# Products of constant tables in TensorE's pauses, in a kernel of two transformer blocks

### What does this kernel compute?

```python
def first_block(...):
    h = concatenate([meta, x])
    for l in range(2):
        h = h + 0.5 * swiglu(rmsnorm(h, norm_gains[l, 0]), ...)
        h = h + mixer(rmsnorm(h, norm_gains[l, 1]), w_in[l], ...)
        h = h + 0.5 * swiglu(rmsnorm(h, norm_gains[l, 2]), ...)
    return rmsnorm(h, final_norm)[:, N_META:]

def second_block(x, ...):
    for i in range(2):
        m = short_conv_mixer(x, ...) if i == 0 else dsa_mixer(x, ...)
        x = layer_norm(DEEPNORM_ALPHA * x + m, ln1_g[i], ln1_b[i])
        f = hier_moe(x, ...)          # top group, then 2 of its 8 experts
        x = layer_norm(DEEPNORM_ALPHA * x + f, ln2_g[i], ln2_b[i])
    return x
```

### What was edited?

A function `fill(b, n)` puts n products of two constant tables (`mean_d`, 128x128, and the first 256 columns of the table itself, float32) into bank b, and nobody reads the results. It is called with 13 in each of two mixers, 19 at the convolution, 7 in three of four layer norms, 8 in attention, and 6 and 15 in each of two router stages: 116 products in all. Nothing else is changed.

```diff
--- before.py
+++ after.py
@@ -616,10 +616,16 @@
                 if k == KD - 1:
                     st.done(ins, bank_full[reader][b])
 
+            def fill(b, n):
+
+                claim(b)
+                for _ in range(n):
+                    nc.tensor.matmul(bank[b][:, 0:SEQ], const("mean_d"), CST[:, 0:SEQ], start=True, stop=True)
+
             def rms_norm(squares=SQ, n=T):
                 column_means(7, "mean_d", rows(squares, n), "act")
 
-            def layer_norm(b, order=range(KD)):
+            def layer_norm(b, order=range(KD), fills=7):
 
                 claim(b)
                 for i, k in enumerate(order):
@@ -629,6 +635,7 @@
                 st.done(ins, bank_full["dve"][b])
                 held[b] = "dve"
                 column_means(b + 1, "mean_d", rows(SQ, SEQ), "act")
+                fill(b + 2, fills)
 
             def ffn(l, j):
 
@@ -690,6 +697,7 @@
 
                 plan_ = WOVEN[l]
                 units, nq = plan_.units, plan_.n
+                fill(2, 13)
                 st.need(zn_ready, KD)
                 gates = gate_quarters(nq)
                 v = cols_of(("in3", l), 304)
@@ -912,6 +920,7 @@
                 products(2, "act", "act", [[(bank[2][:, 0:ROW], small("rel", 32), const("onehot", 32))]])
 
             def convolution():
+                fill(2, 19)
                 st.need(x_tile, KD)
                 for k in range(KD):
                     for q, e in ((1, "act"), (2, "dve"), (0, "dve")):
@@ -950,6 +959,7 @@
                 products(1, "act", None, [[(bank[1][:, 0:SEQ], const("mean64"), LG2[:, 1, :])]])
                 st.need(d2p)
                 turns(2, "act", "act", [(bank[2][:, t * P:(t + 1) * P], CKN[:, t * P:(t + 1) * P]) for t in range(2)])
+                fill(7, 8)
                 st.need(xl_ready)
                 for q in range(8):
                     split_products(3 + q % 4, "act", pairs(SQ, XN, KD, SEQ))
@@ -1031,6 +1041,7 @@
                           [(bank[4 + q][:, kk * P:(kk + 1) * P],
                             X2[:, (q % 2) * 4 + kk, q // 2 * P:(q // 2 + 1) * P]) for kk in range(4)])
 
+                fill(1, 6)
                 st.need(d2p)
                 B = bank[1]
                 products(1, "dve", "dve",
@@ -1124,6 +1135,7 @@
                         if not (peeled and u == 0):
                             put(b - 1, (u - 1) % GROUP, peeled and u == 1)
 
+                fill(4, 15)
                 group(0)
                 n = own_and_more(pe, l, group)
                 down(GROUP * n - 1, GROUP - 1, n - 1)
@@ -1146,7 +1158,7 @@
             attention()
             layer_norm(4)
             experts(1)
-            layer_norm(4, SUM_ORDER)
+            layer_norm(4, SUM_ORDER, 0)
 
 
         @block.scalar
```

### What does the profiler show before the change?

One profiled execution on the slowest core, in us unless ns is written; L12 is line 12 of the kernel. 1 busy time (PEld: TensorE's weight loads), 2 busy tenths in 40 slices (PEclk: granted clock), 3 DMA queues, 4 the chain that ended last, 5 costly groups with the idle time before them and its releaser, 6 DMA issues.

```text
span 2730.7 us, 47823 instructions
## 1 busy us (share of the span) xinstructions
PE 2502.7 (92%) x19338; PEld 2067.9 (76%) x19338; DVE 1054.1 (39%) x2380; ACT 887.7 (33%) x1488; POOL 1057.9 (39%) x437
## 2 busy tenths in 40 slices
PE   7999999999999989999987899999888779999997
PEld 7998878999999887899987555555577675555554
DVE  3413734543442283544074332322226443232323
ACT  4434423444443353344432122121124522122121
POOL 6874523788788463578773000000034320000000
PEclk9999979999999999999998999999988989999999
DMA  7545512454554532355565899999853149999996
GB/s 240 176 149 142 170 32 93 155 177 155 178 186 149 135 139 76 108 170 166 178 165 214 326 422 421 421 421 421 358 173 117 36 198 407 421 421 421 421 421 255
DMA packets 287884, 644.09 MB, mean 236 GB/s; under 512 B 35584, under 2 KB 209792, under 8 KB 238336
## 3 DMA queue, kind: packets, MB, share of 16 engines
q1 hardware_dynamic: 284672, 635.79, 62.9%
q10 hardware_dynamic: 2176, 3.15, 0.5%
q0 software_dynamic: 896, 3.15, 0.4%
HBM read 637.85 MB, written 4.19 MB: 235 GB/s over the span
## 4 chain that ended last, share of the span: by engine, by line
PE 77%; DMA 10%; DVE 9%; ACT 2%; issue 1%; SPq 0%; POOL 0%; DVEq 0%; ACTq 0%
PE bank L582 39%; DMA wring<-in_exp_w 10%; PE bank L1110 7%; PE bank L1088 6%; PE bank L546 5%; PE bank L681 4%; PE bank L1121 3%; PE bank L1067 3%; PE bank L1080 3%; PE bank L615 1%; PE bank L759 1%; DVE ARENA L1973 1%; PE bank L834 1%; DVE XN_rounded L1570 1%; PE bank L556 1%
## 5 line engine op out<-in xcount | busy, mean ns | idle before, releaser
L2030 POOL TENSOR_TENSOR wring_rounded<-wring,wring_rounded 128x1024 fp32r<-128x1024 f32 (+1 forms) x400 | 1029.7, 2587 | 564.0 <-ACT wring_rounded L1181 563.5
L582 PE MATMUL bank<-SQ_rounded,wring_rounded 128*128 128x272 f32 (+1 forms) x3968 | 744.7, 288 | 28.7 <-POOL wring_rounded L2030 17.7
L582 PEld LDWEIGHTS bank<-SQ_rounded,wring_rounded 128*128 128x128 f32 x3968 | 624.4, 190 | 32.0 <-POOL wring_rounded L2030 13.7
L582 PE MATMUL bank<-XN_rounded,wring_rounded 128*128 128x272 f32 (+1 forms) x1984 | 569.4, 287 | 0.0
L1181 ACT ACTIVATE wring_rounded<-wring 128x1024 fp32r<-128x1024 f32 (+1 forms) x400 | 441.7, 1106 | 353.3 <-PE bank L582 346.8
L582 PE MATMUL bank<-ARENA_rounded,wring_rounded 128*128 128x272 f32 (+1 forms) x3456 | 434.8, 288 | 13.3 <-DVE ARENA L1737 4.2
L582 PEld LDWEIGHTS bank<-ARENA_rounded,wring_rounded 128*128 128x128 f32 x3456 | 430.1, 191 | 17.3 <-DVE ARENA L1737 4.4
L582 PEld LDWEIGHTS bank<-XN_rounded,wring_rounded 128*128 128x128 f32 x1984 | 377.0, 190 | 0.2
L1470 ACT ACTIVATE ARENA<-bank 128x512 f32<-128x512 f32 x128 | 76.4, 597 | 671.8 <-PE bank L1110 671.8
L1110 PE MATMUL bank<-wring,ARENA 128*32 128x512 f32 x2048 | 246.2, 598 | 40.4 <-DVE ARENA L1973 30.3
L1088 PE MATMUL bank<-ARENA 64*128 64x256 f32 x2048 | 255.7, 389 | 1.6 <-ACT ARENA L1462 1.6
(11 more groups left out here) (241 smaller groups left out, 2321.2 us busy)
## 6 DMA issues: line engine op xcount, KB each, us to landing
wring<-in_exp_w SPq DMA_DIRECT2D x256, 1024.0 KB, 17.9
ARENA<-in_exp_w SPq DMA_DIRECT2D x128, 1024.0 KB, 16.5
wring<-in_ffn_w_gate SPq DMA_DIRECT2D x44, 1024.0 KB, 5.5
wring<-in_ffn_w_up SPq DMA_DIRECT2D x44, 1024.0 KB, 8.1
wring<-in_ffn_w_down SPq DMA_DIRECT2D x32, 1408.0 KB, 6.2
wring<-in_w_in SPq DMA_DIRECT2D x14, 2048.0 KB, 7.9
wring<-in_conv_w_in SPq DMA_DIRECT2D x24, 512.0 KB, 5.4
wring<-in_attn_w_in SPq DMA_DIRECT2D x5, 2048.0 KB, 7.7
```

The source lines that it names most:

```text
L582: ins = nc.tensor.matmul(o, rounded(a_[:, k, cols]), rounded(x), start=(start and k == 0 and j == 0), stop=(stop and k == len(tiles) - 1 a ...
L2030: st.done(nc.gpsimd.tensor_tensor(rounded(low), low, part(high), ALU.subtract), wl_ready)
```

### How fast was the old version?

| what | value |
|---|---|
| time, median of 3 runs | 2732.22 us (2731.74 to 2734.68) |
| the profiled execution's own time | 2732.64 us |
| its span | 2730.7 us |
| mean granted clock of TensorE | 0.963 |
| TensorE matmul, busy | 2502.7 us (92%) |
| TensorE weight load, busy | 2067.9 us (76%) |
| VectorE / ScalarE / GpSimd, busy | 1054.1 / 887.7 / 1057.9 us |
| TensorE's share of the chain that ended last | 77% |
| VectorE's and DMA's share of it | 9% and 10% |

### Faster or slower?

New time over old: 0.9948, so faster.

The changed kernel takes 2717.74 us (median of 5 runs, 2714.32 to 2722.23) where the kernel before takes 2732.22 us in runs beside it. The ratio is 0.9948, 95% interval 0.9933 to 0.9962: 14.5 us less. The execution that was profiled is the quickest of the five, 2714.32 us with a span of 2712.4 us, so its trace shows 18.3 us less than the trace of before.

A forecast was written before the change was run, and what follows sets the result against it. TensorE was taken to set the pace, slowed by low clock after pauses. Gains of 4 (mixers), 1.6 (convolution), 11.8 (routers) and 4 (attention) made 21 us, less one for overrun: 2712 us, range 2704 to 2723.

The forecast's parts named there:

- That the low clock behind the pauses is the loss, and that filled pauses remove it: TensorE's pauses leave clocks of 0.50 to 0.60 behind; products holding 2.4 GHz let following work run at full rate.
- the products just fit: Thirteen need 5.9 us in the mixer's 5.9; seven, six, fifteen need 3.2, 2.7, 6.8 in 3.56, 3.02, 6.79.
- one microsecond off for overrun: A little overrun, place not named, takes one back from the 21 us gain.
- Gains of 4 us in the mixers, 1.6 at the convolution and 4 in attention: 2 us for each of two mixers, 1.6 at the convolution, 2 us for each of two pauses in attention.
- Routers 11.8 us: Two router stages, 5.9 us each: 2.5 from the logits, 1.2 from the counting product, 2.2 from the first gather.
- the predicted 1.2 and 2.2: In each router, the counting product gains 1.2 of its 2.40 us, the first gather 2.2 of its 5.91.
- the whole expert stage moves forward with its start: Router gains lie ahead of the first expert block, whose weights already wait, so the whole expert stage starts earlier.
- The way to slower: Clock falls under router's narrow products; six and fifteen overrun by 2.4 and 6.7 us; 2742 us. Slower by over 0.2%: 0.04.

The follow-up runs named there:

- second pair: Changed kernel and kernel before, both unaltered, traced and timed once more: 2719.27 us beside 2734.43 us, ratio 0.9947.
- a program that is alike up to there: The change with its products in the two mixers and at the convolution only, none in norms, routers and attention: 2731.55 us, ratio 0.9991 to the kernel before.

### Why was the prediction right, and which term was too large?

The main cause of the measured gain is TensorE's clock. In the kernel before, the clock stood at 0.5 to 0.6, all or most of the time at its lower level of 1.2 GHz, in the first microseconds of work behind the pauses. With products in the pauses it stands at 1.00 there, behind the logits' pause for the first 3 us only, and the seven sections of the trace that lie behind the pauses (first products of both mixers, convolution, both routers, two of attention) take 206.2 us in place of 224.9 (204.6 and 222.4 in a second pair of traces). With the same 116 products cut to eight columns, the clock was down to 0.64 and 0.62 again behind the second mixer's and the convolution's pause and to 0.50 at the start of the first gather, those sections took 223.4 us, and the time was 2731.3 us: no gain. Those narrow products left 2.0 to 2.6 us of most pauses idle, but in front of the gathers only 0.4, so there the low clock is not explained by an idle TensorE.

- **That the low clock behind the pauses is the loss, and that filled pauses remove it: right.** It works pause by pause. With products in mixers and convolution alone the mixers' first products took 14.5 us each (16.3 and 17.5 before) and the routers stayed at 28.0 and 28.1 us; with products in norms and routers alone it was the other way round (mixers 16.5 and 16.0 us, routers 24.2 and 23.5).
- **That the products just fit: right but for one.** TensorE's remaining waits are 0.2 to 0.6 us at mixers, convolution and routers. In attention eight products ran partly at the low clock and ended about 1 us after the weights were ready. The sum had taken one microsecond off for overrun, without saying where.
- **Gains of 4 us in the mixers, 1.6 at the convolution and 4 in attention: right in size, attention partly by luck.** The first pair of traces gives 4.9, 1.6 and 4.2 us, the second 3.6, 1.4 and 5.7. The prediction gave 2 us to each of two pauses in attention. The first products behind the first of them gave 1.5 us (1.3 in the second pair), and the work behind the second gave 1.1 us (1.0) with its overrun taken off. The rest, 1.7 us (3.4), came in between, in products with nothing added among them: that piece took 27.63 us in the kernel before and 25.96 and 24.27 in the two traces of the changed one. In the variant with more products between the logits, whose attention has the same products, it took 27.63 us, so this part is not a steady gain.
- **Routers 11.8 us: too large.** They gave 8.0 us (7.1 in the second pair). The part that missed is the logits. The prediction took 2.5 us for them; they went from 7.07 us to 6.11 and 6.23 in the two routers, which is 0.9 each (from 6.42 and 7.08 to 6.23 in the second pair). The clock held for the first 3 us and then fell to 0.50 while the logits still ran. At full clock they took 4.96 us in the kernel with products in norms and routers only, so 2.1 was the most to be had. With products 128 columns wide put between them they ended after 5.3 us at a clock of 1.00, which made each router 0.8 to 1.0 us shorter. In the first router the counting product and the gather gave 1.1 and 2.1 us, near the predicted 1.2 and 2.2.
- **That the whole expert stage moves forward with its start: right.** From the end of the gather to the start of attention it took 477.6 us before and 479.0 in the changed kernel (477.6 and 477.5 in the second pair); in the second stage, to the end of the kernel, 484.8 and 485.2 (484.9 and 484.8).
- **The way to slower**, a clock that falls under the router's narrow products and added products behind it that run at half clock and overrun: its first half happened in the changed kernel, its second did not in the routers. The clock fell under the logits, but the six and fifteen products behind took 2.87 and 6.69 us and ended in time. With products in norms and routers alone the second half happened in part, in the first router: fifteen products took 8.15 us and pushed the gather back. It cost about what the logits at full clock had gained, and no more.
- **2712 us against 2717.7.** The measured time lies in the forecast range, 2704 to 2723. The sections explain 18 to 19 us, against the 20 that were forecast, and both pairs of traces differ by as much (18.3 and 17.4 us). The medians differ by 14.5 and 15.2 us. The missing 3 us can lie in the other work, which differs by 8 us between traces; the traced executions of the changed kernel were quicker than its medians. Other executions left no trace, so this stays open.

The Trainium skill, page "TensorE: Matmul & The Clock Gate", Part 1, says that the low clock is the default and that activity releases it, and that idle gaps in a loop of products bring it back. The traces agree at the second mixer: 0.50 behind an idle pause of 5.9 us, 1.00 behind the same pause filled. At the gather activity as the profile counts it was not enough: eight-column products ran there for 6.5 us, and the clock stayed at 0.50.

### What carries over to other kernels?

When TensorE's first products behind a wait run at half the granted clock, the wait costs more than its length: 1.4 to 3.1 us more at the mixers and the convolution here, on the path, though TensorE counts as busy. Products that nobody reads can buy that back, if TensorE has nothing else to do, if together they fill the wait and end inside it, and if what follows keeps the clock up. Here they did it at 256 columns each; at eight columns they gained nothing. Judge such a change by the sections it touches in the trace: a part worth 5 to 6.5 us there could not be seen in the total, which spreads from run to run.

### What did the runs show of the hardware that was not expected?

- The same instructions took 209.5 and 215.8 us in the first mixer, with mean clocks of 0.90 and 0.87, in two traces of the changed kernel, and 216.5 us in a program that is alike up to there. Over 22 runs of the kernel before the time went from 2721.95 to 2738.01 us. The Trainium skill, page "TensorE: Matmul & The Clock Gate", Part 1, says that the kernel's start relative to the clock's monitor differs from run to run, and with it the number of products at the low clock. The spread of clocks agrees with that; no run here shows the monitor itself.
- The low stretch moves rather than vanishes: under the logits in the changed kernel, under the fifteen added products of the first router in the variant with norms and routers alone, under attention's eight products in both traces of the change. Where it falls on products that nobody waits for, it costs only their overrun.
- Fifteen added products in front of the first gather took nearly the same time at either width: 6.69 us with 256 columns, at a clock of 1.00, and 6.5 us with eight columns, at 0.50. TensorE counted as busy in both, and the gather behind them took 3.84 us in the first case and 5.76 in the second.
- The convolution's output products, behind the next unfilled pause, took 24.8 to 25.7 us in the four traces with full-width products ahead of its input products and 23.6 to 24.6 in the four others (chain of waits), so about 1 of the convolution's 1.6 us may be given back there; why was not tested.
